# Two joints of a two-block transformer kernel: the first norm and projection, and the turn behind the second output projection

## The chip, the core and the metric

The kernel runs as one program on one NeuronCore of a Trainium2 chip. The engines used are TensorE (PE in the rows, with its weight loads as PEld), VectorE (DVE), ScalarE (ACT), GpSimdE (POOL), and the DMA queues that SyncE (SP) and ScalarE issue on. The metric is device time of one execution in microseconds (us), the median of several runs.

## The reference, cut to what matters

A first block of two layers and a second block of one layer work on 512 tokens of 1024 features in float32. The lines that bear on the change are the two norms with the products behind them:

```
n = rmsnorm(h, attn_norm[l])                     # first block, layer 0: h is the input x
proj = n @ w_in[l]                               # 1024 -> 2560 columns
...
y = hybrid_mixer(modulate(rms_norm(x, pre_norm_mix), sh1, sc1), ...)    # ends in mixed @ w_out_2
x = x + (1 + g1) * rms_norm(y, post_norm_mix)
h = modulate(rms_norm(x, pre_norm_mlp), sh2, sc2)
y = square(relu(h @ w_ff1)) @ w_ff2
```

## The kernel before

Every large product is made of three matmuls: an operand is split into a rounded high part and the rest, a low part, and the kernel adds high by high, high by low and low by high. Weights are split in quarters of 1024 columns: ACT writes the high part (`w_hi`, line 961), POOL the low part (`w_lo`, line 897, four pieces a quarter), into a ring of four quarters. The order of every engine's work is written out by hand, one stream per engine; semaphores join the streams. PSUM has eight banks; `bank_plan` says which bank each result takes, and a bank can be written again when its reader has counted it free.

**The beginning.** ACT's queue loads the whole table of constants (identity, rotation, masks: 1418 columns) and the gains of the first norm; SP's queue loads the first quarter of the first weights, the four token tiles of x, the three other quarters, then small tables and the next weights. PE turns x from tokens by features into features by tokens with 32 transposes (lines 2383 and 2388): token tile t, feature tile f goes to bank f, columns t. The transposed gains (`cols0`, line 2379) come before the last token tile. DVE copies each bank to `h` (line 1596); ACT makes the high part `n_hi` from `h` times the gain (line 1023), with the splits of the weight quarters 1 to 3 between them; DVE makes the low part `n_lo` from `h` (`raw_lo`, line 1560). The 1/rms factor is applied later, to the results. The first product (`vs`, by token tiles, 24 matmuls a quarter, lines 2254 to 2256) writes banks 0 to 3, which held x's feature tiles 0 to 3. It waits for all four banks before its first matmul, and for two feature tiles of `n_lo` a quarter.

The squares for the norm are ACT's (line 984), DVE adds them up (line 1541), PE sums them over the partitions (`norm_sums`, line 2267) between the tiles of the third quarter, ACT takes the root, DVE the reciprocal, and PE spreads it (`spread`, line 2289) in the fourth quarter. `angles` on DVE, after about 70 us, is the first to wait for the constants beyond the identity.

**Behind the second output projection.** For each token tile t: DVE adds the two halves of the product (`y_add`, line 2109), POOL multiplies by a gain (`row_gains`, line 905), ACT squares, DVE makes the new rows of x (`new_rows`, line 2122, two halves), ACT squares those, DVE adds eps (`rows_eps`, line 2127), ACT takes the root, and DVE makes a diagonal matrix of 1/rms (`row_factor`, lines 2131 and 2132). PE then multiplies the rows by the diagonal matrix (`scaled_columns`, line 2895), which scales and turns them at once: 6 feature tiles a token tile, the last two feature tiles later. ACT makes `n_hi` and a full copy of each feature tile (lines 1463 and 1465), DVE the low part (line 1556), and the product `ff1` begins. Between its gains POOL makes the low parts of the first two quarters of `ff1`'s weights.

Of the kernel before, what the change touches and what calls it, by code (L numbers as in the profile page):

```python
# [19 lines left out]
F32 = mybir.dt.float32  # L20
# [265 lines left out]
def bank_plan(st):  # L286
    b = Banks()
    b.ffn = {}
    b.take("cols0", 7)
    for f in range(DT):  # L290
        b.take(("x", f), f)

# [178 lines left out]
def build(nc, a):  # L471
# [7 lines left out]
    with ExitStack() as ctx:  # L479
# [55 lines left out]
        ada_in, ada_used = sem("ada_in"), sem("ada_used")  # L535
        consts_in, pos_in = sem("consts_in"), sem("pos_in")
        x_in = [sem(f"x_in{t}") for t in range(NT)]
# [157 lines left out]
        def _(sp):  # L695
# [89 lines left out]
            load_first(2, landed[0])  # L785
            load_first(3, landed[0])
            for name, (at, k) in ROWS0.items():
                if name != "attn_norm":
                    sp.dma_start(rows[0][at:at + k, :], row_view(name)).then_inc(gains_in, 16)
# [83 lines left out]
        def _(pool):  # L873
# [33 lines left out]
            def gains_and_weights():  # L907

                g = STR["ff1", 0].g0
                for half in range(2):  # L910
                    emptied(pool, ("pg1_row", half))
                row_gains(0, 3)
                lo(g, g + 1, g - 3, range(0, 2))
                row_gains(3, 5)
                lo(g, g + 1, g - 3, range(2, 4))
                row_gains(5, 6)
                lo(g + 1, g + 2, g - 2, range(0, 2))
                row_gains(6, 8)
                lo(g + 1, g + 2, g - 2, range(2, 4))

# [25 lines left out]
        def _(act):  # L946
            act.dma_start(const[:, :], a["consts"]).then_inc(consts_in, 16)
            act.dma_start(rows[0][0:DEPTH * DT, :], row_view("attn_norm")).then_inc(gain_in, 16)
# [91 lines left out]
            for l in range(DEPTH):  # L1040
                g0 = STR["vs", l].g0
                if l == 0:
                    ensure(g0 + 1)
                    emptied(act, "cols0")
                    for f in range(DT):
                        if f in (3, 5, 7):
                            ensure(g0 + f // 2 + 1)
                        raw_hi(("attn", 0), f, (free[f], BK["x", f][1] + 1))
                    squares(("attn", l), lambda f: h[:, f, :], lambda f: (free[f], BK["x", f][1] + 1))
                ensure(g0 + 4)  # L1050
# [470 lines left out]
        def _(dve):  # L1521
# [72 lines left out]
            emptied(dve, "cols0")  # L1594
            for f in range(DT):
                dve.tensor_copy(h[:, f, :], filled(dve, ("x", f))[:, :]).then_inc(free[f], 1)
                if f >= 1:
                    emptied(dve, ("x", f - 1))
                    raw_lo(("attn", 0), f - 1)
            emptied(dve, ("x", DT - 1))  # L1600
            raw_lo(("attn", 0), DT - 1)

# [544 lines left out]
            y_add(3, 1)  # L2147
            new_rows(2)
            row_factor(1)
            new_rows(3, (0,))  # L2150
            rows_eps(2)
            new_rows(3, (1,))
            rows_eps(3)
# [84 lines left out]
        def _(pe):  # L2238
# [95 lines left out]
            def tokens(keys, g0, raw=None, beside=None):  # L2334

                outs = [bank(key) for key in keys]
                for q in range(4):
                    wh, wl = quarter(g0 + q)
                    if raw is not None:
                        for k in (2 * q, 2 * q + 1):  # L2340
                            pe.wait_ge(rawlo_ready, RAW[raw] + k + 1)
                    for t in range(NT):
                        for k in (2 * q, 2 * q + 1):
                            c = (k % 2) * S
                            last = product(outs[t][:, :], n_hi[:, k, t * P:(t + 1) * P], n_lo[:, k, t * P:(t + 1) * P],
                                           wh[:, c:c + S], wl[:, c:c + S], k == 0, k == DT - 1)
                        if t == NT - 1:
                            last.then_inc(quarter_done, 1)
                        if beside is not None:
                            beside(q, t)  # L2350
# [21 lines left out]

            pe.wait_ge(consts_in, 16)
            outs = [bank(("x", f)) for f in range(DT - 1)]
            for t in range(NT):
                if t == NT - 1:
                    k = DEPTH * DT
# [3 lines left out]
                pe.wait_ge(x_in[t], 16)  # L2381
                for f in range(DT - 1):
                    last = pe.transpose(outs[f][:, t * P:(t + 1) * P], xin[:, t, f * P:(f + 1) * P], ident)
                    if t == NT - 1:
                        last.then_inc(full[f], 1)
            out = bank(("x", DT - 1))
            for t in range(NT):
                last = pe.transpose(out[:, t * P:(t + 1) * P], xin[:, t, D - P:D], ident)
            last.then_inc(full[DT - 1], 1)
            pe.wait_ge(ones_set, 4)  # L2390
# [21 lines left out]
            for l in range(DEPTH):  # L2412

                def beside_values(q, t):
                    if (q, t) == ((2, 1) if l == 0 else (1, NT - 1)):
                        norm_sums(("attn", l))
                    if (q, t) == ((3, 0) if l == 0 else (2, 1)):
                        spread(("attn", l))
# [483 lines left out]
            for t in range(NT):  # L2902
                pe.wait_ge(diag_ready, t + 1)
                for f in range(DT - 2):
                    scaled_columns(t, f)
# [69 lines left out]
```

## Time and profile before

| | us |
|---|---|
| median of 3 runs (lowest, highest) | 1839.47 (1838.89, 1842.81) |
| profiled execution, its own time | 1840.33 |
| span of that execution, first to last instruction | 1838.6 |
| PE busy | 1788.3 |

Times in the rows count from the start of the span. PE is the busiest engine by far; a wait is worth looking at where PE stands still or runs slowly. A row of the timeline gives start, duration, engine, line, operation, output and inputs, the count when equal instructions were merged, and in brackets the idle time before it with what ended it. Matmuls overlap, so the distance of two starts is their price, not the duration of one. A float32 product of 128x128 that is no transpose stands in the trace as two matmuls.

### The profile page before, as it was taken

Reading aid. Unit: us, or ns where it says so; the run is one execution under the profiler, and the core shown is the slowest. Engines: PE = TensorE matmul, PEld = TensorE weight load, DVE = VectorE, ACT = ScalarE, POOL = GpSimd, SP = SyncE. Lnnn points to the kernel's source line nnn. Section 1 sums busy time; section 2 is a strip of 40 time slices with the busy share of each in tenths; the row PEclk is TensorE's granted clock in tenths of the full one; section 3 lists DMA queues with packets and bytes.
Section 4 is the critical chain, followed back from the end, with each engine's and each line's share of the span. In section 5 each row is a group of like instructions: output and inputs, shape, how many; then the busy total and the mean of one; then the engine's idle time right before and its main releaser. Section 6 shows DMA issues by size and latency. Waiting matters only on the chain. (4 is left out here: it accounts for less than half of the span.)

```text
span 1838.6 us, 25389 instructions
## 1 busy us (share of the span) xinstructions
PE 1788.3 (97%) x8577; PEld 1433.6 (78%) x8577; DVE 1020.2 (55%) x1782; ACT 764.5 (42%) x1262; POOL 921.9 (50%) x1174
## 2 busy tenths in 40 slices
PE   7999999999999999999999999998999999999998
PEld 6777888888887876788888888876666778888886
DVE  4777656666656337666666655633476552222224
ACT  4434533333334334453333333475466652322222
POOL 5543446555465553265554655356211655555555
PEclk9999999999999999999999999999999999999999
DMA  7221224433423221134334432314101122222221
GB/s 251 93 92 47 81 69 160 148 135 127 148 92 115 92 92 47 47 103 145 129 137 148 160 114 67 117 34 175 46 1 47 46 70 96 109 91 91 91 92 47
DMA packets 102023, 183.51 MB, mean 100 GB/s; under 512 B 6794, under 2 KB 66748, under 8 KB 99900
## 3 DMA queue, kind: packets, MB, share of 16 engines
q1 hardware_dynamic: 101772, 181.80, 28.0%
q8 instruction: 44, 0.72, 0.2%
q10 hardware_dynamic: 176, 0.73, 0.1%
q14 instruction: 31, 0.25, 0.0%
HBM read 180.42 MB, written 2.10 MB: 99 GB/s over the span
## 5 line engine op out<-in xcount | busy, mean ns | idle before, releaser
L897 POOL TENSOR_TENSOR w_lo<-raw,w_hi 128x256 fp32r<-128x256 f32 (+1 forms) x1148 | 898.3, 818 | 897.4 <-ACT w_hi L961 897.4
L2254 PE MATMUL ps<-n_hi,w_hi 128*128 128x512 f32 x1368 | 544.2, 398 | 10.8 <-issue 3.8
L2256 PE MATMUL ps<-n_hi,w_lo 128*128 128x512 f32 x1368 | 534.6, 391 | 0.0
L2255 PE MATMUL ps<-n_lo,w_hi 128*128 128x512 f32 x1368 | 534.4, 391 | 0.0
L961 ACT ACTIVATE w_hi<-raw 128x1024 fp32r<-128x1024 f32 (+2 forms) x331 | 306.9, 936 | 355.6 <-PE ps L2256 218.1
L2254 PEld LDWEIGHTS ps<-n_hi,w_hi 128*128 128x128 f32 x1368 | 257.3, 188 | 68.5 <-issue 10.6
L2255 PEld LDWEIGHTS ps<-n_lo,w_hi 128*128 128x128 f32 x1368 | 257.5, 188 | 54.8 <-issue 2.6
L2256 PEld LDWEIGHTS ps<-n_hi,w_lo 128*128 128x128 f32 x1368 | 257.1, 188 | 55.2
L2254 PE MATMUL ps<-x_hi,w_hi 128*128 128x512 f32 x416 | 167.2, 402 | 0.1
L1884 DVE TENSOR_TENSOR ps<-ps,sq 128x512 f32<-128x512 f32 x88 | 61.3, 699 | 184.0 <-PE ps L2256 181.7
L2256 PE MATMUL ps<-x_hi,w_lo 128*128 128x512 f32 x416 | 162.3, 390 | 0.0
L2255 PE MATMUL ps<-x_lo,w_hi 128*128 128x512 f32 x416 | 162.1, 390 | 0.0
L1166 ACT ACTIVATE zc<-ps,cpar 128x512 f32<-128x512 f32 x88 | 68.3, 777 | 202.1 <-DVE ps L1884 202.1
L1905 DVE TENSOR_TENSOR h<-h,ps 128x512 f32<-128x512 f32 x176 | 111.3, 679 | 64.7 <-PE ps L2256 64.7
L2254 PE MATMUL ps<-w_hi,n_hi 128*128 128x512 f32 x224 | 91.8, 410 | 7.8 <-issue 3.7
L2254 PEld LDWEIGHTS ps<-x_hi,w_hi 128*128 128x128 f32 x416 | 78.1, 188 | 23.4 <-DVE h L1905 6.4
L2180 DVE TENSOR_TENSOR zy<-zy,ps 128x512 f32<-128x512 f32 x56 | 38.2, 687 | 100.6 <-PE ps L2256 100.6
L2256 PEld LDWEIGHTS ps<-x_hi,w_lo 128*128 128x128 f32 x416 | 78.1, 188 | 16.8
L2255 PEld LDWEIGHTS ps<-x_lo,w_hi 128*128 128x128 f32 x416 | 78.2, 188 | 15.4 <-issue 0.5
L2254 PE MATMUL ps<-w_hi,x_hi 128*128 128x512 f32 x224 | 87.3, 390 | 1.2 <-DVE zy L2180 1.2
L2255 PE MATMUL ps<-w_lo,n_hi 128*128 128x512 f32 x224 | 88.1, 393 | 0.0
L2256 PE MATMUL ps<-w_hi,n_lo 128*128 128x512 f32 x224 | 88.0, 393 | 0.0
(317 smaller groups left out, 2248.7 us busy)
## 6 DMA issues: line engine op xcount, KB each, us to landing
raw<-in_w_up SPq DMA_DIRECT2D x44, 1024.0 KB, 6.7
raw<-in_w_ff SPq DMA_DIRECT2D x32, 1024.0 KB, 6.1
raw<-in_w_in SPq DMA_DIRECT2D x26, 1024.0 KB, 7.1
zb<-in_ada_w SPq DMA_DIRECT2D x16, 1536.0 KB, 8.0
raw<-in_w_down SPq DMA_DIRECT2D x44, 512.0 KB, 4.2
raw<-in_w_out SPq DMA_DIRECT2D x12, 1024.0 KB, 6.8
raw<-in_w_in SPq DMA_DIRECT2D x4, 512.0 KB, 9.6
za<-in_x SPq DMA_DIRECT2D x4, 512.0 KB, 7.4
```

Source lines behind the costliest of these rows:

```text
L897: last = pool.tensor_tensor(part[0], part[1], part[2], ALU.subtract)
L961: act.activation(split_quarter(st.kind, w_hi, g % 4, q), raw_quarter(st.kind, raw[st.index % 2], q), ACT.Copy).then_inc(whi_ready, 1)
L1166: act.activation(rb[t], ps[t][:, :], ACT.Identity, bias=cpar[:, 4 * t + 3:4 * t + 4], scale=cpar[:, 4 * t + 2:4 * t + 3]).then_inc(conv_be ...
L1884: dve.tensor_tensor(ps[t][:, :], ps[t][:, :], factor, ALU.mult).then_inc(up_scaled, 1)
L1905: dve.tensor_tensor(h[:, m, :], h[:, m, :], ps[4 + m % 4][:, :], ALU.add)\
L2180: dve.tensor_tensor(y_token[t][half], y_token[t][half], ps[4 + t][:, :], ALU.add)\
L2254: pe.matmul(out, l_hi, r_hi, start=start, stop=False)
L2255: pe.matmul(out, l_hi, r_lo, start=False, stop=False)
L2256: return pe.matmul(out, l_lo, r_hi, start=False, stop=stop)
```

## The change

At the beginning, the table of constants is split: the identity alone (128 columns) is loaded on ACT's queue, the other 1290 columns on SP's queue behind the first weights. The feature tiles of x take other banks: tiles 4 to 7 the banks 0 to 3, tiles 0 to 3 the banks 4 to 7. For tiles 0 to 3 ACT makes `n_hi`, and DVE `n_lo`, straight from the bank; their copy to `h` goes to ACT, behind the last `n_hi`. DVE copies tiles 4 to 7 between its first low parts. The first product waits for each bank at its own first use. The transposed gains come after the first token tile. `norm_sums` moves by two tiles (from quarter 2, tile 1 to tile 3), `spread` from quarter 3, tile 0 to tile 2.

Behind the second output projection DVE's order changes, POOL waits for all new rows before the last two low-part pieces, and PE takes feature tiles 0 and 1 of the token tiles 2 and 3 ahead of the rest.

```diff
-    b.take("cols0", 7)
+    b.take("cols0", 3)
     for f in range(DT):
-        b.take(("x", f), f)
+        b.take(("x", f), (f + 4) % 8)
...
             load_first(3, landed[0])
+            sp.dma_start(const[:, P:NCONST], a["consts"][:, P:NCONST]).then_inc(consts_in, 16)
...
                 row_gains(6, 8)
+                pool.wait_ge(rows_set, 2 * NT)
                 lo(g + 1, g + 2, g - 2, range(2, 4))
...
-            act.dma_start(const[:, :], a["consts"]).then_inc(consts_in, 16)
+            act.dma_start(const[:, 0:P], a["consts"][:, 0:P]).then_inc(ident_in, 16)
...
-                        raw_hi(("attn", 0), f, (free[f], BK["x", f][1] + 1))
-                    squares(("attn", l), lambda f: h[:, f, :], lambda f: (free[f], BK["x", f][1] + 1))
+                        if f < HT:
+                            act.activation(n_hi[:, f, :], filled(act, ("x", f))[:, :], ACT.Copy,
+                                           scale=raw_gain(("attn", 0), f)).then_inc(rawhi_ready, 1)
+                        else:
+                            raw_hi(("attn", 0), f, (freed(("x", f)), BK["x", f][1] + 1))
+                    for f in range(HT):
+                        act.wait_ge(rawlo_ready, f + 1)
+                        act.activation(h[:, f, :], ps[BK["x", f][0]][:, :], ACT.Copy).then_inc(freed(("x", f)), 1)
+                    squares(("attn", l), lambda f: h[:, f, :], lambda f: (freed(("x", f)), BK["x", f][1] + 1))
...
-            for f in range(DT):
-                dve.tensor_copy(h[:, f, :], filled(dve, ("x", f))[:, :]).then_inc(free[f], 1)
-                if f >= 1:
-                    emptied(dve, ("x", f - 1))
-                    raw_lo(("attn", 0), f - 1)
-            emptied(dve, ("x", DT - 1))
-            raw_lo(("attn", 0), DT - 1)
+            def x_copy(f):
+                dve.tensor_copy(h[:, f, :], filled(dve, ("x", f))[:, :]).then_inc(freed(("x", f)), 1)
+
+            def first_lo(f):
+                dve.wait_ge(rawhi_ready, f + 1)
+                dve.scalar_tensor_tensor(n_lo[:, f, :], ps[BK["x", f][0]][:, :], raw_gain(("attn", 0), f),
+                                         n_hi.bitcast(F32)[:, f, :], ALU.mult, ALU.subtract).then_inc(rawlo_ready, 1)
+
+            x_copy(4)
+            first_lo(0)
+            first_lo(1)
...
             new_rows(2)
+            rows_eps(2)
             row_factor(1)
-            new_rows(3, (0,))
-            rows_eps(2)
-            new_rows(3, (1,))
+            new_rows(3)
             rows_eps(3)
...
-                outs = [bank(key) for key in keys]
+                outs = [ps[BK[key][0]] for key in keys]
...
                     for t in range(NT):
+                        if q == 0:
+                            bank(keys[t])
...
-            pe.wait_ge(consts_in, 16)
-            outs = [bank(("x", f)) for f in range(DT - 1)]
+            pe.wait_ge(ident_in, 16)
             for t in range(NT):
-                if t == NT - 1:
+                if t == 1:
...
-                for f in range(DT - 1):
-                    last = pe.transpose(outs[f][:, t * P:(t + 1) * P], xin[:, t, f * P:(f + 1) * P], ident)
+                for f in (4, 0, 1, 5, 2, 6, 3):
+                    out = bank(("x", f)) if t == 0 else ps[BK["x", f][0]]
+                    last = pe.transpose(out[:, t * P:(t + 1) * P], xin[:, t, f * P:(f + 1) * P], ident)
...
-                    if (q, t) == ((2, 1) if l == 0 else (1, NT - 1)):
+                    if (q, t) == ((2, NT - 1) if l == 0 else (1, NT - 1)):
                         norm_sums(("attn", l))
-                    if (q, t) == ((3, 0) if l == 0 else (2, 1)):
+                    if (q, t) == ((3, 2) if l == 0 else (2, 1)):
                         spread(("attn", l))
...
                 pe.wait_ge(diag_ready, t + 1)
-                for f in range(DT - 2):
+                for f in range(DT - 2 if t < 2 else 2):
+                    scaled_columns(t, f)
+            for f in range(2, DT - 2):
+                for t in (2, 3):
                     scaled_columns(t, f)
```

On DVE, the beginning of the program stood so before:

```order
L1593 COPY cols<-ps 128x16
L1596 COPY h<-ps 128x512 x2
L1560 SCALAR_TENSOR_TENSOR n_lo<-h,cols,n_hi 128x512
L1596 COPY h<-ps 128x512
L1560 SCALAR_TENSOR_TENSOR n_lo<-h,cols,n_hi 128x512
L1596 COPY h<-ps 128x512
L1560 SCALAR_TENSOR_TENSOR n_lo<-h,cols,n_hi 128x512
L1596 COPY h<-ps 128x512
```

and stands so now, up to the first sum of the squares:

```order
L1602 COPY cols<-ps 128x16
L1605 COPY h<-ps 128x512
L1609 SCALAR_TENSOR_TENSOR n_lo<-ps,cols,n_hi 128x512 x2
L1605 COPY h<-ps 128x512
L1609 SCALAR_TENSOR_TENSOR n_lo<-ps,cols,n_hi 128x512
L1605 COPY h<-ps 128x512
L1609 SCALAR_TENSOR_TENSOR n_lo<-ps,cols,n_hi 128x512
L1605 COPY h<-ps 128x512
L1569 SCALAR_TENSOR_TENSOR n_lo<-h,cols,n_hi 128x512 x4
L1550 TENSOR_TENSOR ss<-ss,sq 128x512 x7
```

Four of the eight copies left the engine, and the first two low parts stand behind one copy instead of three.

On ACT, the same place stands so now (before, line 1023 read `n_hi<-h,cols` eight times with the same three splits of `w_hi` between, and the squares followed at once):

```order
L1051 ACTIVATE n_hi<-ps,cols 128x512 x3
L963 ACTIVATE w_hi<-raw0 128x1024
L1051 ACTIVATE n_hi<-ps,cols 128x512
L1025 ACTIVATE n_hi<-h,cols 128x512
L963 ACTIVATE w_hi<-raw0 128x1024
L1025 ACTIVATE n_hi<-h,cols 128x512 x2
L963 ACTIVATE w_hi<-raw0 128x1024
L1025 ACTIVATE n_hi<-h,cols 128x512
L1057 ACTIVATE h<-ps 128x512 x4
L986 ACTIVATE ss<-h 128x512
```

Four copies from PSUM came to ACT, between the last high part and the first square.

On PE, the scaled turns of the token tiles 1 to 3 (`zb` holds the rows, `ss` the diagonal matrices) stood so before the first matmul of `ff1`:

```order
L2895 MATMUL ps<-ss,zb 128x128 [waits diag_ready]
L2895 MATMUL ps<-ss,zb 128x128 x5
L2895 MATMUL ps<-ss,zb 128x128 [waits diag_ready]
L2895 MATMUL ps<-ss,zb 128x128 x5
L2895 MATMUL ps<-ss,zb 128x128 [waits diag_ready]
L2895 MATMUL ps<-ss,zb 128x128 x5
```

and stand so now:

```order
L2917 MATMUL ps<-ss,zb 128x128 [waits diag_ready]
L2917 MATMUL ps<-ss,zb 128x128 x5
L2917 MATMUL ps<-ss,zb 128x128 [waits diag_ready]
L2917 MATMUL ps<-ss,zb 128x128
L2917 MATMUL ps<-ss,zb 128x128 [waits diag_ready]
L2917 MATMUL ps<-ss,zb 128x128 x9
```

Four turns of tile 2 moved behind the wait for the last diagonal matrix; the first turn of tile 3, which completes feature tile 0, now follows that wait directly in both, but with four turns fewer in front of it.

## Rows read from the trace of the kernel before

**Rows 1.** The page, part 1 (busy us, share, instructions)
```profile
PE 1788.3 (97%) x8577; PEld 1433.6 (78%) x8577; DVE 1020.2 (55%) x1782; ACT 764.5 (42%) x1262; POOL 921.9 (50%) x1174
```

**Rows 2.** Waits of PE, whole span: us in total, times, longest
```profile
PE ps L2254 <- issue: 7.5, 2, 3.8
PE ps L2895 <- DVE ss L2132: 4.2, 3, 2.7
```

**Rows 3.** Timeline of PE, start: start us, us, engine, line, operation, count
```profile
7.78 4.62 PE L2383 MATMUL ps<-const,za 128*128 128x128 f32 x21 [7.78 <-DMA za<-in_x]
...
12.49 0.98 PE L2383 MATMUL ps<-const,za 128*128 128x128 f32 x7
...
17.58 0.47 PE L2254 MATMUL ps<-w_hi,n_hi 128*128 128x512 f32 x1 [3.67 <-issue]
```

**Rows 4.** Timeline of DVE and ACT, start
```profile
12.93 1.29 DVE L1596 COPY h<-ps 128x512 f32<-128x512 f32 x2 [0.16 <-PE ps L2383]
...
13.71 1.33 ACT L1023 ACTIVATE n_hi<-h,cols 128x512 fp32r<-128x512 f32 x2 [4.71 <-DVE h L1596]
...
15.82 0.74 DVE L1560 SCALAR_TENSOR_TENSOR n_lo<-h,cols,n_hi 128x512 fp32r<-128x512 f32 x1
...
16.48 0.68 DVE L1596 COPY h<-ps 128x512 f32<-128x512 f32 x1
```

**Rows 5.** DMA issues of the first 60 us: KB each, us to landing
```profile
raw<-in_w_in SPq DMA_DIRECT2D x6, 1024.0 KB, 7.5
...
const<-in_consts ACTq DMA_DIRECT2D x1, 709.0 KB, 4.8
```

**Rows 6.** Stretches: busy us of PE, PEld, DVE, ACT, POOL; PEclk, DMA share, GB/s
```profile
7.00:7.50 0.50, 0.00 (x0) 0.00 (x0) 0.00 (x0) 0.50 (x1) 0.00 (x0) 1.00 1.06 434
...
19.00:20.00 1.00, 1.00 (x4) 0.73 (x4) 1.00 (x3) 1.00 (x2) 1.00 (x2) 0.50 1.05 410
22.00:23.00 1.00, 1.00 (x5) 0.77 (x4) 1.00 (x3) 0.84 (x2) 1.00 (x2) 0.79 0.77 201
23.00:33.00 10.00, 10.00 (x45) 8.00 (x43) 9.38 (x9) 6.63 (x11) 9.12 (x9) 1.00 0.54 155
...
1473.00:1474.00 1.00, 1.00 (x7) 1.00 (x7) 0.80 (x3) 0.83 (x4) 0.00 (x0) 0.54 0.06 16
```

**Rows 7.** Timeline, the first norm's squares, their adds and sums
```profile
23.43 0.62 ACT L984 ACTIVATE ss<-h 128x512 f32<-128x512 f32 x1
...
25.08 8.11 DVE L1541 TENSOR_TENSOR ss<-ss,sq 128x512 f32<-128x512 f32 x7
...
33.34 1.02 PE L2267 MATMUL ps<-ones,ss 128*128 128x1 f32 x8 [0.24 <-DVE ss L1541]
```

**Rows 8.** Timeline of SP and ACT: the third set of weights
```profile
33.91 18.61 SPq L707 DMA_DIRECT2D raw<-in_w_in  x4
...
50.05 1.05 ACT L961 ACTIVATE w_hi<-raw 128x1024 fp32r<-128x1024 f32 x1
```

**Rows 9.** Timeline of PE behind the second output projection
```profile
1467.92 1.60 PE L2895 MATMUL ps<-ss,zb 128*128 128x128 f32 x12 [1.22 <-DVE ss L2132]
...
1474.71 3.77 PE L2895 MATMUL ps<-ss,zb 128*128 128x128 f32 x24 [0.23 <-DVE ss L2132]
1479.73 0.47 PE L2254 MATMUL ps<-n_hi,w_hi 128*128 128x512 f32 x1 [1.24 <-DVE n_lo L1556]
```

**Rows 10.** Timeline of DVE, POOL and ACT at the same place
```profile
1468.63 2.92 DVE L2122 SCALAR_TENSOR_TENSOR zb<-za,rstd,zb 128x512 f32<-128x512 f32 x2
...
1469.82 2.31 POOL L897 TENSOR_TENSOR w_lo<-raw,w_hi 128x256 fp32r<-128x256 f32 x2
...
1473.06 0.74 DVE L2122 SCALAR_TENSOR_TENSOR zb<-za,rstd,zb 128x512 f32<-128x512 f32 x1
...
1475.31 0.29 DVE L2132 TENSOR_SCALAR ss<-const,rstd 128x128 f32<-128x128 f32 x1
...
1477.41 0.78 ACT L1463 ACTIVATE n_hi<-ps,more 128x512 fp32r<-128x512 f32 x1 [2.33 <-PE ps L2895]
```

More of the change, by code:

```diff
@@ L535, in build @@
         ada_in, ada_used = sem("ada_in"), sem("ada_used")
-        consts_in, pos_in = sem("consts_in"), sem("pos_in")
+        ident_in, consts_in, pos_in = sem("ident_in"), sem("consts_in"), sem("pos_in")
         x_in = [sem(f"x_in{t}") for t in range(NT)]
@@ L1594, in _ @@
             emptied(dve, "cols0")
-            for f in range(DT):
-                dve.tensor_copy(h[:, f, :], filled(dve, ("x", f))[:, :]).then_inc(free[f], 1)
-                if f >= 1:
-                    emptied(dve, ("x", f - 1))
-                    raw_lo(("attn", 0), f - 1)
-            emptied(dve, ("x", DT - 1))
-            raw_lo(("attn", 0), DT - 1)
+            def x_copy(f):
[7 more added lines that the diff above has]
+            first_lo(1)
+            x_copy(5)
+            first_lo(2)
+            x_copy(6)
+            first_lo(3)
+            x_copy(7)
+            for f in range(HT, DT):
+                emptied(dve, ("x", f))
+                raw_lo(("attn", 0), f)
             def angles():
@@ L2381, in _ @@
                 pe.wait_ge(x_in[t], 16)
-                for f in range(DT - 1):
-                    last = pe.transpose(outs[f][:, t * P:(t + 1) * P], xin[:, t, f * P:(f + 1) * P], ident)
+                for f in (4, 0, 1, 5, 2, 6, 3):
+                    out = bank(("x", f)) if t == 0 else ps[BK["x", f][0]]
+                    last = pe.transpose(out[:, t * P:(t + 1) * P], xin[:, t, f * P:(f + 1) * P], ident)
                     if t == NT - 1:
-                        last.then_inc(full[f], 1)
+                        last.then_inc(full[BK["x", f][0]], 1)
             out = bank(("x", DT - 1))
@@ L2388, in _ @@
                 last = pe.transpose(out[:, t * P:(t + 1) * P], xin[:, t, D - P:D], ident)
-            last.then_inc(full[DT - 1], 1)
+            last.then_inc(full[BK["x", DT - 1][0]], 1)
             pe.wait_ge(ones_set, 4)
```

## The prediction, made before the changed kernel had run

> **What bounds the kernel now.** I read the page first: PE is busy for 97% of the span [rows 1], so time can be won only where PE stands still or runs slowly. The waits of PE name two such places that the change touches: PE waits twice, 7.5 us together, before products of line 2254 with nothing behind them that the view can name, and three times, 4.2 us together, before the scaled turns [rows 2]. Then I read the timeline at both places and the clock of the stretches.
>
> At the start, PE has nothing until x lands at 7.78. It turns 21 tiles in 4.62 us, 0.22 us each, then 7 in 0.98 us, 0.14 each, and stands still for 3.67 us before the first product at 17.58 [rows 3]. What ended that wait is read from the order of the code: the product waits for all of the first four banks, and DVE's fourth copy (16.48 + 0.68 = 17.16) is the last to free one [rows 4]; 17.58 is 0.42 us behind its end. Then the granted clock is at its lower level, 1.2 GHz, from 19.0 until 22.42: in the stretch 22 to 23 it is 0.79, so (1 - 0.79)/0.5 = 0.42 us of it are at half [rows 6].
>
> **The first joint, part by part.** *The table of constants.* 709 KB go on ACT's queue beside the first weights and x [rows 5]. Only 128 of 1418 columns stay there, 64 KB; the other 645 KB now queue behind x. At 434 GB/s [rows 6] that is 660,000 / 434,000 = 1.5 us of transfer in front of x's first tile. The bounds are 0, if one queue alone cannot fill the engines in the first 3 us, and 1.5. I take 1.3, near the upper end, since the transfers share a rate that is already reached before x lands. x lands at 6.5. The issue on SP costs no path: what queues behind it is small tables, and the next weights (priced below as a rival).
>
> *The turns.* 21 of them at 0.22 us from 6.5, and the gains' turn of about 0.2 us now among them: the last token tile begins at 11.3. If the faster rate comes earlier, that tile's own landing bounds it: three more 512 KB tiles at 434 GB/s are 3.6 us, 10.1. I take 11.2, before 12.49: 1.3 us.
>
> *From the last token tile to the first product*, before 17.58 - 12.49 = 5.09 us. Now: a first reader starts 12.93 - 12.49 = 0.44 behind that tile's start [rows 3, 4]. Feature tile 0 is second in the new order, so ACT starts at 0.44 + 0.14 = 0.58, and two high parts take 1.33 [rows 4]: 1.91. DVE's first low part starts 0.12 behind the first high part, at 1.40; one takes 0.66 from start to start (15.82 to 16.48), so the second starts at 2.06 and ends at 2.80. With 0.42 to PE: 3.2 us. The banks are no limit: tile 4 is copied before the first low part, and tiles 5 to 7 are wanted one by one, each 6 matmuls later. DVE reading PSUM instead of SBUF is not in the trace for this operation; its copies from PSUM take 0.68 where its low parts take 0.74 [rows 4], so I take no difference, bounds -0.1 and +0.3 us each. The first product starts at 11.2 + 3.2 = 14.4 instead of 17.58: **3.2 us**, bounds 1.7 (nothing from the table) and 4.5.
>
> POOL's low part of weight quarter 1 becomes the tightest neighbour: ACT's split starts about 2.5 us behind the last token tile's start and takes 1.05 (the size of row 50.05 [rows 8]), and four pieces at the 1.155 us of a row beside DVE (2.31 for two [rows 10]) end 8.2 us behind it, at 19.4. PE wants it after 24 matmuls. In a full stretch 45 matmuls stand in 10 us, one of them cut by its edge [rows 6], 10/44 = 0.227 us each; 24 take 5.5 us, so PE wants it at 19.9. It is hidden by 0.5 us; if pieces run longer, that is lost one for one, at most about 1 us.
>
> *The clock.* Before, PE did 1.4 us of products after 3.67 us of standing still and then fell to half for 3.42 us, which costs half of it, 1.7 us. Now it stands still for 14.4 - (11.2 + 11 turns at 0.14 = 12.7) = 1.7 us. I take it that the clock then stays: **1.7 us**, bounds 0 and 1.7.
>
> The Trainium skill (TensorE: Matmul & The Clock Gate, Part 4) says that a transpose does not count as work for the clock's release. By that rule the products would begin at 1.2 GHz, and this term would be 0. The trace disagrees: with nothing but transposes run, their price fell from 0.22 to 0.14 us [rows 3].
>
> *The norm.* Four copies come to ACT between the high parts and the squares. The eight high parts cost 0.67 each (1.33 for two [rows 4]) and the three splits 1.05 [rows 8]: 8.5 us from 11.8, so 20.3; four copies, priced as high parts, until 23.0, where before the first square came at 23.43 [rows 7]. DVE's seven adds started 1.65 behind it, held by the last low part, and took 8.11 us. DVE is free earlier now: from 23.6 they end at 31.7 at the old pace, and at 28.8 if POOL pauses (a DVE operation with two inputs in SBUF takes 0.74 us alone and 1.46 beside POOL [rows 10]). PE reaches the sums, two tiles later, at 14.4 + 72 matmuls at 0.227 = 30.8. Before it waited 0.24 us there [rows 7]. I take no difference, bounds +0.2 and -1. At the old place PE would come 12 matmuls, 2.7 us, earlier and wait. The root and the spread have 3 tiles, 4.1 us, between the sums and the new place, as before 3.
>
> First joint: 3.2 + 1.7 + 0 = 4.9 us. It is carried on: what follows is fed by engines that wait for PE or for each other.
>
> **The second joint.** DVE's two row updates of tile 2 take 2.92 us while POOL's low parts run; one without them takes 0.74 [rows 10]. POOL now waits for all new rows, so they cost about 2.2 (the first is still beside a gain), 0.7 less. But `rows_eps(2)` now stands before the second diagonal and waits for an ACT square of the first half, and the last two diagonals meet POOL's pieces, which moved to them. The last diagonal ended at 1475.60 [rows 10]; I take between 0 and 0.4 us earlier, 0.2.
>
> What the turns' order gives: before, ACT began on feature tile 0 at 1477.41, 1.81 us after that diagonal, because turns of tile 2 stood in front at 3.77/24 = 0.157 us a matmul [rows 9]. Now one turn, two matmuls, 0.31 us, and two hops of about 0.1: 0.5 us. That is 1.3 earlier. `ff1` starts 2.32 us behind ACT's start (1477.41 to 1479.73), now 1475.9 + 2.3 = 1478.2. Until then PE has 18 matmuls left: at 1.60/12 = 0.133 us they end at 1478.3, at half clock at 1480.7. The clock fell at 1473.1 before (0.54 in that stretch [rows 6]). PE is as thinly used now, so a fall somewhere here is to be expected again, and its place shifts. I take **1.2 us**, bounds -0.9 and +1.7. POOL's two pieces end by 1473.0 + 2.3 = 1475.3, 2.9 us before PE needs them: hidden.
>
> **Sum.** 4.9 + 1.2 = 6.1 us. The profiled execution took 1840.33 itself, which gives 1834.2; it lies 0.9 above the median of the runs, and against that median, 1839.47, the forecast is 1833.4.
>
> **Rivals.** *Half clock at the first products* (the turns and the pause before them leave PE at 1.2 GHz for 3.4 us): 1.7 us lost, 1835.1. For it: it was so at 19.0. Against: the pause is less than half as long. The Trainium skill's rule on transposes, above, would make this case. *The second joint gives nothing*, because the 18 matmuls run at half clock and hold `ff1` back: 1839.5 - 4.9 = 1834.6. For it: the clock fell here before. *Both*: 1836.3. *The table's move does not bring x forward*, because SP's queue alone starts slowly: 1.3 us lost, 1834.7. *Slower*: SP now issues one more transfer, 0.5 us, before the third weights. Their issue stood at 33.91 and they take 7.5 us to land [rows 5, 8], so 41.9. ACT wants them at 50.05 - 4.9 = 45.2, and waits in order, with the results of the u products queued behind it. If the long queue held the landing beyond 45.2, each us is one lost; from 51.3 all 6.1 are gone, and at 56 the kernel takes 1844. Against it: 3.3 us of room, and no more bytes in all.
>
> **Chances.** Forecast, 1831.5 to 1835.0 with its own bounds: 0.54, the table's rival with it 0.07. Half clock at the start 0.15; second joint nothing 0.11; both 0.06; slower 0.03; nothing seen here 0.04. A measurement of this kernel cannot tell 0.2% (3.7 us, 1835.8) from no change. All but the last three are faster by more, less the tails: 0.81; the same 0.15; slower 0.04. The range is 1830.5 to 1837: its lower end is the upper bounds of both joints (4.5 + 1.7 + 1.7 + 0.2 = 8.1, and 0.9 of scatter), the upper end takes in both half clocks.
>
> **What would show it.** Right: x's first turn near 6.5, the first product near 14.4 and no stretch at 0.50 behind it; everything behind the first product near 5 us sooner, from 40 us to the end; ACT's first high part behind the second joint 0.5 us after the last diagonal, and `ff1` 1.2 us sooner relative to the end of the second output projection. Wrong: a first product later than 16, PE waiting for the low part of quarter 1 or for the sums by over 1 us, or a gain at 40 that is gone by 90.

## The result, and the profile after

The median went from 1838.89 us (1838.22 to 1842.81) to **1829.94 us** (1829.05 to 1831.95), five runs each: ratio 0.9949, 95% interval 0.9936 to 0.9963. That is 8.95 us faster, where 6.1 had been forecast (counted from 1839.47); the time lies 0.56 us below the range. The profiled execution of the changed kernel took 1829.05 us.

The page of the changed kernel, its first lines, which answer to [rows 1]:

```profile
span 1827.0 us, 25406 instructions
...
PE 1783.6 (98%) x8577; PEld 1430.2 (78%) x8577; DVE 1017.7 (56%) x1778; ACT 765.8 (42%) x1266; POOL 922.8 (51%) x1174
```

PE has the same 8577 instructions and is busy 4.7 us less; the span is 11.6 us shorter, so the other 6.9 us are time in which PE stood still. The waits of PE in the changed kernel (us in total, times, longest):

```profile
PE ps L2274 <- issue: 4.3, 3, 3.7
PE ps L2917 <- DVE ss L2153: 4.3, 3, 2.3
```

Against [rows 2], the two "issue" waits of 7.5 us are three of 4.3: the wait of 3.67 us for the first product has become one of 1.5, and its releaser is now a low part (timeline below). The other of the two, 3.84 us at 1258 us in the second block, is no place that the change touches, although the prediction counted it there; it is still 3.71 us. The three waits before the scaled turns, which the prediction named as its second place, are no shorter: 4.3 us against 4.2. What PE gained in the second joint is the wait for `ff1`, 1.24 us before [rows 9] and 0.35 now, and turns at full clock.

**The beginning.** Timeline of PE in the changed kernel, columns as in [rows 3]:

```profile
6.57 1.73 PE L2405 MATMUL ps<-const,za 128*128 128x128 f32 x7 [6.57 <-DMA za<-in_x]
...
8.44 3.75 PE L2405 MATMUL ps<-const,za 128*128 128x128 f32 x21
12.03 0.60 PE L2410 MATMUL ps<-const,za 128*128 128x128 f32 x4
14.12 0.47 PE L2274 MATMUL ps<-w_hi,n_hi 128*128 128x512 f32 x1 [1.50 <-DVE n_lo L1609]
...
17.63 0.39 PE L2274 MATMUL ps<-w_hi,n_hi 128*128 128x512 f32 x1
...
59.27 0.54 PE L2422 MATMUL ps<-const,zb 88*128 88x88 f32 x5
...
60.93 0.47 PE L2274 MATMUL ps<-w_hi,n_hi 128*128 128x512 f32 x1 [0.24 <-DVE cols L1654]
```

The same places in the kernel before, where [rows 3] end:

```profile
22.69 0.40 PE L2254 MATMUL ps<-w_hi,n_hi 128*128 128x512 f32 x1
...
64.88 0.54 PE L2400 MATMUL ps<-const,zb 88*128 88x88 f32 x5
...
68.20 0.47 PE L2254 MATMUL ps<-w_hi,n_hi 128*128 128x512 f32 x1 [1.90 <-DVE zd L1637]
```

The last row is a wait of PE that the prediction had passed over: 1.90 us in front of the value product, the second product by token tiles. It is 0.24 now. Both kernels run the same number of matmuls, so equal places can be subtracted. The rows at 17.63 and 22.69 are the 16th matmul of the first product. Timeline of ACT and DVE at the beginning of the changed kernel, answering to [rows 4] and [rows 7]:

```profile
11.74 1.84 ACT L1051 ACTIVATE n_hi<-ps,cols 128x512 fp32r<-128x512 f32 x3 [4.18 <-PE ps L2405]
12.46 1.41 DVE L1609 SCALAR_TENSOR_TENSOR n_lo<-ps,cols,n_hi 128x512 fp32r<-128x512 f32 x2
...
19.34 2.05 ACT L1057 ACTIVATE h<-ps 128x512 f32<-128x512 f32 x4
21.24 0.66 ACT L986 ACTIVATE ss<-h 128x512 f32<-128x512 f32 x1
22.46 7.37 DVE L1550 TENSOR_TENSOR ss<-ss,sq 128x512 f32<-128x512 f32 x7 [1.02 <-ACT sq L986]
30.55 0.95 PE L2287 MATMUL ps<-ones,ss 128*128 128x1 f32 x8
44.45 1.05 ACT L963 ACTIVATE w_hi<-raw 128x1024 fp32r<-128x1024 f32 x1
```

**Behind the second output projection.** All engines of the changed kernel, from the gains' turns on (the same turns began at 1465.66 before):

```profile
1456.01 1.03 PE L2803 MATMUL ps<-const,more 128*128 128x128 f32 x8
...
1458.95 1.27 POOL L906 TENSOR_TENSOR za<-zy,rotF 128x512 f32<-128x512 f32 x1 [0.82 <-DVE zy L2130]
1458.98 2.45 DVE L2143 SCALAR_TENSOR_TENSOR zb<-za,rstd,zb 128x512 f32<-128x512 f32 x2
...
1462.21 1.42 DVE L2143 SCALAR_TENSOR_TENSOR zb<-za,rstd,zb 128x512 f32<-128x512 f32 x2
...
1465.00 0.29 DVE L2153 TENSOR_SCALAR ss<-const,rstd 128x128 f32<-128x128 f32 x1
...
1465.87 0.78 ACT L1472 ACTIVATE n_hi<-ps,more 128x512 fp32r<-128x512 f32 x1 [1.10 <-PE ps L2917]
...
1468.18 0.47 PE L2274 MATMUL ps<-n_hi,w_hi 128*128 128x512 f32 x1 [0.35 <-DVE n_lo L1565]
```

Measured from the gains' turns, the last diagonal ends at 1465.29 - 1456.01 = 9.28 us against 1475.60 - 1465.66 = 9.94 [rows 10], ACT begins at 9.86 against 11.75, and `ff1` at 12.17 against 14.07 [rows 9].

The two profiled executions differ by 11.6 us in span:

| stretch, by PE's starts | gain, us | forecast |
|---|---|---|
| up to the first product (17.58, 14.12) | 3.46 | 3.2 |
| its first 15 matmuls (5.11 long, 3.51) | 1.60 | 1.7 |
| from there to the parameters' turns (64.88, 59.27) | 0.55 | 0 |
| those turns, to the value product (3.32 long, 1.66) | 1.66 | - |
| from there to the gains' turns (1397.46 long, 1395.08) | 2.38 | 0 |
| the second joint (14.07 long, 12.17) | 1.90 | 1.2 |

The fifth stretch holds one place that the change touches: at 590 us the first product of layer 1 calls the same helper, and PE's wait in front of it fell from 0.62 to 0.35 us. The rest of its gain is the clock: up to 1247 us of the kernel before the lead of equal matmuls stays between 7.1 and 7.5 us, and then moves only around stretches at 1.2 GHz. Here is a stretch of the second block before, and nearly the same instructions after, in the columns of [rows 6]. Before:

```profile
1316.00:1323.00 7.00, 7.00 (x26) 4.08 (x25) 3.13 (x10) 2.03 (x8) 1.70 (x3) 0.51 0.01 2
```

After, with the first products ahead of it:

```profile
14.00:24.00 10.00, 9.88 (x44) 8.21 (x45) 8.87 (x11) 9.56 (x16) 9.39 (x11) 1.00 0.98 323
...
1306.00:1313.00 7.00, 5.51 (x32) 3.38 (x30) 5.05 (x16) 4.10 (x11) 2.90 (x4) 1.00 0.01 2
```

At 1.2 GHz the kernel before fell about 3 us further behind there: by the starts of equal matmuls the changed kernel is 7.4 us ahead in front of that stretch and 10.5 behind it; other stretches of this kind gave some back. The first of the two rows after shows the first products at full clock. Without this clock 9.4 us are left, 0.8 of them the clock again (at the second joint, below); the medians differ by 8.95.

### The profile page after: what moved, and what is told of

It is laid out like the page before. It is cut to its first block and busy times, and to the rows that moved or that the text cites. A ratio compares the mean times of both kernels' runs of the same rounds, so it can differ in the third digit from the quotient of the medians.

```text
span 1827.0 us, 25406 instructions
## 1 busy us (share of the span) xinstructions
PE 1783.6 (98%) x8577; PEld 1430.2 (78%) x8577; DVE 1017.7 (56%) x1778; ACT 765.8 (42%) x1266; POOL 922.8 (51%) x1174
```

## The experiments

Theory: the gain is the first product's (by code and clock), the second joint's, and a pause at the value product that the prediction did not see. Rivals: the extra is the norm's; or it is the clock alone, at places that the change does not touch. The kernel before was timed again beside each group of four variants, in the order below: medians 1839.54, 1838.15 and 1839.76.

**The bank waits alone, in the kernel before.** `tokens()` asks for each bank at its first use, as the changed kernel does:

```diff
-                outs = [bank(key) for key in keys]
+                outs = [ps[BK[key][0]] for key in keys]
...
+                        if q == 0:
+                            bank(keys[t])
```

> The kernel before with one part of the change alone: the product by token tiles waits for each bank at its first use. Theory A (the part of the gain that the forecast missed is this wait, in the value product of layer 0, whose banks 0 to 3 held the transposed parameters): PE's pause of 1.94 us at 66 us shrinks to 0.3 to 0.5 us, 1.5 us gained there; at the start the first product waits for DVE's second low part (end 16.56) and not for the fourth copy (17.16), so it starts near 16.9, 0.7 us gained; together 2.2 us, about 1836.7. Theory B (the missed part came from fewer stretches at half clock): the pause at 66 us stays at 1.9 us, only 0.7 us is gained, about 1838.2.

Measured: 1835.82 us, ratio 0.9985 (0.9972 to 0.9998). Timeline of PE in this kernel:

```profile
16.80 0.47 PE L2254 MATMUL ps<-w_hi,n_hi 128*128 128x512 f32 x1 [2.90 <-DVE n_lo L1560]
...
33.11 1.02 PE L2267 MATMUL ps<-ones,ss 128*128 128x1 f32 x8 [2.43 <-DVE ss L1541]
...
66.31 0.47 PE L2254 MATMUL ps<-w_hi,n_hi 128*128 128x512 f32 x1 [0.24 <-DVE cols L1633]
...
1460.08 1.03 PE L2783 MATMUL ps<-const,more 128*128 128x128 f32 x8
...
1473.33 0.47 PE L2254 MATMUL ps<-n_hi,w_hi 128*128 128x512 f32 x1 [1.24 <-DVE n_lo L1556]
```

The same kernel's clock over the first products:

```profile
14.00:24.00 10.00, 7.20 (x32) 5.98 (x33) 9.47 (x15) 8.48 (x13) 6.33 (x6) 1.00 1.04 338
```

The first product starts 0.78 earlier, and the granted clock stays full. But PE then comes to the norm's sums 2.2 us too early (2.43 us of waiting against 0.24 [rows 7]): what the beginning gave is taken back there. The pause at the value product fell from 1.90 to 0.24 us with this edit alone. Equal matmuls are then 2.0 us ahead, and stay so up to 1247 us; that fits the 2.2 us expected. The medians differ by more, 3.7 us; what the profiled execution gained beyond the 2.0 came behind that point, with fewer stretches at 1.2 GHz. The old second joint stands here without such a stretch: 1473.33 - 1460.08 = 13.25 us.

**The value product's banks up front again, in the changed kernel:**

```diff
                 outs = [ps[BK[key][0]] for key in keys]
+                if keys[0][:2] == ("va", 0):
+                    for key in keys:
+                        bank(key)
```

> The changed kernel, but the value product of layer 0 waits for its four banks before its first matmul, as before. Theory A: all is equal up to 60 us, then PE stands still for 1.9 us instead of 0.3 us, and the kernel is 1.5 us slower than the changed one, about 1831.4. Theory B: no difference beyond the scatter of half-clock stretches, about 1829.9, and PE's pause at 60 us stays short.

Measured: 1830.33 us (1829.47 to 1831.36), ratio 0.9949 (0.9933 to 0.9964). Timeline of PE:

```profile
62.66 0.47 PE L2274 MATMUL ps<-w_hi,n_hi 128*128 128x512 f32 x1 [1.81 <-DVE zd L1658]
```

The pause is back, with its old releaser: 1.81 us against 0.24. This is the term that was not forecast. The total cannot show it: 1.5 us had been expected there, and the medians differ by 0.4, less than the executions of one kernel do.

**The first product's banks up front again,** the same edit with `("vs", 0)`:

> The changed kernel, but the first product waits for its four banks before its first matmul, as before. The last of them is freed by DVE's copy of feature tile 7, which ends at 16.98: the first product starts near 17.4 instead of 14.1, 3.3 us later, and PE's pause before it is 4.8 us instead of 1.5. If the pause is what brought PE to half clock in the kernel before, a stretch of about 3.4 us at 1.2 GHz comes back behind it and costs 1.7 us more: 1834.9. If the clock does not follow the pause: 1833.2, and no half clock before 30 us.

Measured: 1833.52 us (1832.48 to 1838.23), ratio 0.9973 (0.9962 to 0.9985). Timeline of PE:

```profile
17.53 0.76 PE L2274 MATMUL ps<-w_hi,n_hi 128*128 128x512 f32 x1 [4.78 <-POOL w_lo L898]
...
23.05 0.39 PE L2274 MATMUL ps<-w_hi,n_hi 128*128 128x512 f32 x1
```

Its clock, 1.00 up to 15.0 and then:

```profile
15.00:21.00 6.00, 3.47 (x8) 2.81 (x9) 6.00 (x8) 6.00 (x11) 6.00 (x8) 0.50 1.07 372
```

Waiting for four banks in the new order costs 3.4 us of waiting and 2.0 of clock: the 15 matmuls take 5.52 instead of 3.51. The releaser that the view names, a `w_lo`, had ended at 10.11; what came last by the order of the code was the fourth bank, which a copy of DVE freed, 0.42 us ahead of the product as in the kernel before:

```profile
16.42 0.69 DVE L1605 COPY h<-ps 128x512 f32<-128x512 f32 x1
```

The 5.4 us are all there at the value product (66.34 against 60.93); the median lies only 3.6 above the changed kernel's, nearer to the expectation without a fall of the clock, and the trace shows that fall all the same. So the single bank waits are what makes the new order of turns and copies pay. The clock at the first product goes with the pause in front of it: it fell in both profiles with the four banks up front (3.67 and 4.78 us of pause) and in none of the other twelve. How long the pause is does not decide it alone, as the norm's sums show: a wait of 2.43 us there had full clock behind it (the kernel with the bank waits alone, 31 to 36 us), one of 2.00 us a fall (two experiments on).

**The whole table of constants on ACT's queue again:**

```diff
-            sp.dma_start(const[:, P:NCONST], a["consts"][:, P:NCONST]).then_inc(consts_in, 16)
...
-            act.dma_start(const[:, 0:P], a["consts"][:, 0:P]).then_inc(ident_in, 16)
+            act.dma_start(const[:, :], a["consts"]).then_inc(consts_in, 16)
```

> The changed kernel with the whole table of constants on ScalarE's queue again. If the table stood in front of x by its bytes: x's first turn at 7.8 instead of 6.6 us, the first product 1.2 us later, 15.3, and 1.2 us slower in all, about 1831.1. If what counts is when the last token tile is turned and the turns get faster earlier with x late: under 0.6 us, about 1830.4.

Measured: 1828.28 us (1827.31 to 1831.59), ratio 0.9943 (0.9923 to 0.9962). Timeline of PE:

```profile
7.81 1.73 PE L2404 MATMUL ps<-const,za 128*128 128x128 f32 x7 [7.81 <-DMA za<-in_x]
...
15.83 0.47 PE L2273 MATMUL ps<-w_hi,n_hi 128*128 128x512 f32 x1 [1.32 <-DVE n_lo L1608]
```

x is back at its old landing and the first product 1.71 us later than in the changed kernel, so the table's term is real in the trace. The median doesn't follow (1831.1 or 1830.4 had been expected), which by itself would say that the table is worth nothing. In the trace this kernel is still 1.7 us behind the changed one where the second block's stretches at 1.2 GHz begin (about 1250 us); what turns it round comes there: its profiled execution had a mean clock of 0.997, the changed kernel's 0.995.

**The norm's sums and spread at their old place:**

```diff
-                    if (q, t) == ((2, NT - 1) if l == 0 else (1, NT - 1)):
+                    if (q, t) == ((2, 1) if l == 0 else (1, NT - 1)):
...
-                    if (q, t) == ((3, 2) if l == 0 else (2, 1)):
+                    if (q, t) == ((3, 0) if l == 0 else (2, 1)):
```

> The changed kernel with the sums of the first norm at their old place (quarter 2, tile 1) and the spread at its old place. Theory: the move by two tiles hides a wait. DVE's last add of the squares ends at 29.83 in the changed kernel; at the old place PE comes near 27.8, so it waits 2.0 us there and everything behind is 2.0 us later, about 1831.9 with the same clock. Rival, as the forecast priced it (no difference from the norm): the wait stays under 0.3 us.

Measured: 1831.94 us (1830.08 to 1834.35), ratio 0.9962 (0.9948 to 0.9977). Timeline of PE:

```profile
29.42 1.02 PE L2287 MATMUL ps<-ones,ss 128*128 128x1 f32 x8 [2.00 <-DVE ss L1550]
```

Its clock behind that wait:

```profile
30.00:31.00 1.00, 1.00 (x7) 0.92 (x7) 0.00 (x0) 0.99 (x2) 1.00 (x2) 0.79 0.47 107
31.00:34.00 3.00, 3.00 (x8) 2.32 (x7) 0.18 (x1) 0.18 (x1) 3.00 (x6) 0.50 0.38 83
```

PE waits 2.0 us for the sums, as expected, and then runs 3.4 us at 1.2 GHz (0.42 of the first row, and the second), 1.7 lost: 3.7 us in all. The wait is the move's; the fall of the clock is what this one execution shows behind it. The stretch around it gained only 0.55 against the kernel before (in the table); once the beginning is early, the move is worth 2.0, and 3.7 with the clock. The median stands 3.9 to 4.8 us above those of the three kernels below, which were timed beside it, and 2.0 to 2.9 above the two medians of the changed kernel.

**The old second joint, and two of its parts.** The first undoes all three edits, the second PE's order, the third POOL's wait (`- pool.wait_ge(rows_set, 2 * NT)`):

```diff
-                for f in range(DT - 2 if t < 2 else 2):
-                    scaled_columns(t, f)
-            for f in range(2, DT - 2):
-                for t in (2, 3):
+                for f in range(DT - 2):
                     scaled_columns(t, f)
```

> The changed kernel with all three edits behind the second output projection undone (DVE's order, POOL's wait, PE's order of the turns). From the gains' turns (line 2803) to the first product of ff1 the kernel before took 14.07 us with a stretch at half clock in it, the changed one 12.17 us without one. If the edits are worth the difference: 14.1 us again, 1.9 us slower. If part of it was the clock: without a half-clock stretch there about 13.2 us, 1.1 us slower.

> The changed kernel with PE's order of the turns alone undone. The forecast gives the order nearly all of the second joint: ScalarE's first high part comes 1.3 us later behind the last diagonal matrix (1.8 us instead of 0.58), so 13.3 to 13.5 us from the gains' turns to ff1. Rival (DVE's order and POOL's wait give the gain): under 0.5 us, 12.2 to 12.6 us.

> The changed kernel without POOL's wait for the new rows. The row updates of token tile 2 take 2.9 us again instead of 2.45, the later ones are free, and the last two diagonal matrices do not meet POOL's pieces: the last diagonal ends 0.2 to 0.5 us later, 12.4 to 12.7 us from the gains' turns to ff1. Rival (the wait is worth the 0.66 us by which the last diagonal came earlier): 12.8 us.

Measured: 1827.99 us (ratio 0.9947, 0.9931 to 0.9964), 1827.17 (0.9938, 0.9921 to 0.9955) and 1828.06 (0.9942, 0.9925 to 0.9959). By these medians no part of the second joint is worth anything. The stage itself, from the gains' turns to `ff1`, took 14.88, 14.26 and 12.63 us against 12.17. The first is beyond the 14.1 expected; it ran at 1.2 GHz from 5.8 to 12.7 us behind the gains' turns. Timeline of PE with the old order of turns:

```profile
1453.04 1.04 PE L2803 MATMUL ps<-const,more 128*128 128x128 f32 x8
...
1467.30 0.56 PE L2274 MATMUL ps<-n_hi,w_hi 128*128 128x512 f32 x1 [0.22 <-DVE n_lo L1565]
```

and its clock:

```profile
1461.00:1467.00 6.00, 5.41 (x24) 5.19 (x24) 2.69 (x6) 2.71 (x7) 1.14 (x2) 0.50 0.00 0
```

So 14.26 is the old order and a stretch at 1.2 GHz together, beyond the 13.3 to 13.5 expected. Another kernel separates them: with the first product's banks up front the second joint is the changed one, and it fell to 1.2 GHz at nearly the same place (7.5 us behind the gains' turns, 7.6 here) for as long:

```profile
1466.00:1472.00 6.00, 5.32 (x26) 5.26 (x25) 3.68 (x9) 4.42 (x8) 1.28 (x2) 0.50 0.00 0
```

Its stage took 1471.89 - 1458.18 = 13.71 us: PE's order is worth 0.55 there. POOL's wait is seen cleanly, at full clock. Without it, DVE beside POOL's two pieces (1461.46 to 1463.76):

```profile
1460.26 2.92 DVE L2142 SCALAR_TENSOR_TENSOR zb<-za,rstd,zb 128x512 f32<-128x512 f32 x2
```

With it the two row updates took 2.45 us, so 0.47 was saved, and the stage shows 0.46. The rest of the 2.45 is POOL's gain, which ran until 1460.22; two updates with POOL at rest take 1.42. The Trainium skill (SBUF — State Buffer, "Who interferes with whom") says that a VectorE instruction with both inputs in SBUF is held back by a GpSimd instruction that reads SBUF; the trace agrees, with 2.45 against 1.42.

At full clock the three edits can be told apart, since the kernel with the bank waits alone has the old joint and this one all but POOL's wait. Behind the gains' turns the last diagonal ends at 9.94 us with the old joint, at 9.73 with the new orders, and at 9.28 with POOL's wait too; ACT begins 0.98, 0.58 and 0.58 us behind it (1471.00, 1467.61 and 1465.87). So POOL's wait gives 0.45 us, DVE's order 0.21 and PE's order 0.40, together 1.06 of the 13.25 - 12.17 = 1.08. With the old joint:

```profile
1469.73 0.29 DVE L2132 TENSOR_SCALAR ss<-const,rstd 128x128 f32<-128x128 f32 x1
...
1471.00 0.78 ACT L1463 ACTIVATE n_hi<-ps,more 128x512 fp32r<-128x512 f32 x1 [1.50 <-PE ps L2897]
```

**The changed kernel again, and three variants of the beginning.** By feature tile: the first quarter runs all four token tiles on its first feature tile before the second, so that it needs one low part to begin, and DVE's copies go in front of the later low parts. x first: two token tiles are issued before the first weights. Both: the two together.

```diff
-            load_first(0, first_in[0])
             for t in range(NT):
+                if t == 2:
+                    load_first(0, first_in[0])
                 sp.dma_start(xin[:, t, :], a["x"][0, t * P:(t + 1) * P, :]).then_inc(x_in[t], 16)
...
             x_copy(4)
             first_lo(0)
-            first_lo(1)
             x_copy(5)
-            first_lo(2)
             x_copy(6)
-            first_lo(3)
             x_copy(7)
+            first_lo(1)
+            first_lo(2)
+            first_lo(3)
```

> The changed kernel itself, unaltered, beside the three variants below and on the same chip. First product 13.5 to 14.3 us, the value product's pause 0.5 us, gain against the kernel before in the same call 8 to 10 us, of which about 9.2 us are in the stages (3.5 start, 1.6 clock behind it, 0.6 norm, 1.65 value product, 1.9 second joint) and the rest is half-clock stretches that fall differently.

> The changed kernel, with the first weight quarter taken feature tile by feature tile: PE multiplies tile 0 into all four banks, then tile 1; DVE's order becomes copy 4, low part 0, copies 5 to 7, low parts 1 to 3. The first product then needs one low part, not two: it starts 0.66 us earlier behind the turn of the last token tile (about 2.5 us instead of 3.1), and everything behind is 0.6 us earlier. Rival: the low part of weight quarter 1 on POOL is the next limit (ready about 18.5, wanted at 18.9), so that less than 0.3 us is left at 30 us.

> The changed kernel, with the first two token tiles of x ahead of the first weight quarter on SyncE's queue. x's first turn at 5.1 to 5.4 instead of 6.3 to 6.6 us. If PE's turns bound the start, the first product comes up to 1.2 us earlier; if the landing of the last token tile bounds it (its bytes stand behind as many others as before), 0.3 to 0.6 us. The first weights land 1.2 us later, with about 3 us to spare.

> Both of these edits: first product 0.9 to 1.3 us earlier than in the changed kernel, and about 1 us less in all (1.8 us less against a measured scatter of the median of about 1 us could not be told from it by the total alone, so the starts in the trace decide). Rival: POOL's low part of quarter 1 takes it back behind the first quarter, under 0.5 us left at 30 us.

Measured, in this order: 1829.00 us (1826.61 to 1832.68; ratio 0.9944, 0.9931 to 0.9957), 1827.58 (0.9933, 0.9920 to 0.9946), 1826.61 (1824.96 to 1829.87; 0.9928, 0.9917 to 0.9940) and 1828.38 (0.9933, 0.9918 to 0.9947). The first product began at 14.11, 13.50, 12.77 and 12.77. Timeline of PE with x first:

```profile
4.76 1.76 PE L2406 MATMUL ps<-const,za 128*128 128x128 f32 x7 [4.76 <-DMA const<-in_consts]
...
12.77 0.47 PE L2275 MATMUL ps<-w_hi,n_hi 128*128 128x512 f32 x1 [1.53 <-POOL w_lo L899]
```

These starts scatter from execution to execution, though. In the second run of the changed kernel x landed 0.48 us earlier, and the first product began at the same time:

```profile
7.96 4.72 PE L2405 MATMUL ps<-const,za 128*128 128x128 f32 x21
12.49 0.62 PE L2410 MATMUL ps<-const,za 128*128 128x128 f32 x4
14.11 0.47 PE L2274 MATMUL ps<-w_hi,n_hi 128*128 128x512 f32 x1 [1.00 <-DVE n_lo L1609]
```

The 21 turns took 4.53 us from start to start here and 3.59 in the first run. In each execution the price of a turn falls from 0.21 to 0.11 us, at a turn that differs, while the granted clock reads 1.00 throughout; what makes it fall is not shown. In seven executions of this beginning (these two, and the kernels that differ only behind it) the first product began between 13.50 and 14.30.

x first brings it forward to 12.77, 0.7 to 1.5 us, and keeps about that to the value product (59.57, against 60.30 to 61.11 in five of the seven, which have the changed kernel's norm and value product). Then POOL's low part of the first weights, which now land behind two tiles of x, is what PE waits for (3 us to spare had been expected), so asking for one low part less adds nothing to it. By feature tile alone, the start of 13.50 is no earlier than the earliest of the seven. Counted from the first turn of the last token tile it came after 2.46 us, against 2.86 and 3.11 in the two runs of the changed kernel, so the low part left out is worth 0.4 to 0.65; at the value product (60.46) nothing of it can be told from the scatter. Each variant's median is below the changed kernel's; the intervals overlap, so only the trace shows x first to be the better kernel.

## Why the prediction was wrong, point by point

The sum of 6.1 us was too small; the direction and the named mechanisms held.

- **The step that failed** is the last part of "from the last token tile to the first product", where the banks' waits were weighed for the first product alone ("tiles 5 to 7 are wanted one by one"). The edit is in a helper that the value product calls too. Its banks 0 to 3 held turned parameters, the last of them copied out by DVE, and PE stood 1.9 us for that copy in the waits of before. The prediction put this wait at nothing. The kernel before with only that edit lost the pause (1.90 to 0.24 us), and the changed kernel without it got it back (1.81): 1.6 us, beyond every term of the sum. With it the forecast would have been 7.7.
- *x and the turns.* Forecast 6.5 for x and 11.2 for the last token tile; x came at 6.57 and the tile's first turn at 11.26. With the whole table x came at 7.81. The mechanism is right; that both numbers were met so closely is partly luck, for in the other executions of this beginning x came between 6.09 and 6.79 and the tile between 10.64 and 11.40.
- *To the first product.* Forecast 3.2 us, took 14.12 - 11.26 = 2.86: DVE's first low part came 1.20 behind the tile's start (1.40 forecast), two took 1.41, and PE followed in 0.25 (0.42 forecast). Low parts from PSUM cost no more, as assumed. Quarter 1's low part held nothing up: PE has no wait from 14.12 to the sums.
- *The clock.* Forecast 1.7, came 1.60, with full clock over the first products. The rival with 1.2 GHz there did not come true. The Trainium skill (TensorE: Matmul & The Clock Gate, Part 4) says that turns do not count towards releasing the clock; here turns were all that PE had done, and the products behind them ran at full clock. The prediction's own evidence against the page is weaker than it reads: its 0.14 us is a duration shared out, from start to start the later turns cost (13.31 - 12.49)/7 = 0.12, and the granted clock was 1.00 before the first turn already [rows 6], so no row shows a release.
- *The norm.* Forecast 0 with bounds +0.2 and -1; it was 0.55. ACT's high parts and splits took 7.60 us (11.74 to 19.34) and not 8.5, its four copies 2.05, 0.51 each and not 0.67, so the squares began at 21.24 and the adds ended at 29.83, before PE asked. The move of the sums was priced right in kind: without it PE waits 2.0 us, and loses the clock besides, which had not been priced.
- *The second joint.* Forecast 1.2, was 1.90. The prediction's two terms, 0.2 and 1.3, make 1.5, and it took less for a clock that might fall. ACT's start behind the last diagonal went as worked out (0.58 us, 0.5 forecast). The last diagonal came 0.66 earlier where 0.2 was taken, and the half-clock stretch that was expected again did not come in this execution, so PE's 18 matmuls were no bound: PE waited 0.35 us for DVE. At full clock in both, the code's part is 13.25 - 12.17 = 1.08; the other 0.82 is the clock. So both terms were mis-sized: the 1.3 for PE's order came from rows that were partly at 1.2 GHz, and at full clock the order gives 0.40; the diagonal's 0.66 made up for part of it.
- *Third weights.* ACT split the quarter of [rows 8] at 44.45, 5.6 us sooner than before, just as early as PE was: the slower rival had no part.
- *Carried on.* True: 5.61 us ahead at the parameters' turns, and nothing given back later.

What stays open: why the clock falls where it does in one execution and not in another, and why the price of a turn falls. One profiled execution for each kernel cannot tell.

## What to carry to other kernels

When an edit changes a helper, list every place that calls it and read the wait of each in the trace of before; a cause found at one call is likely to stand at another. Price a move against the schedule that the other parts of the change leave: the stretch with the norm's sums gained half a us against the kernel before, and once the beginning was early, putting them back cost 2.0 us of waiting. Where the scatter of a whole kernel exceeds the effect, compare the starts of equal instructions at the ends of the stage, name the granted clock of both, and ask how far that stage scatters in other executions of the same code. A price read from a stretch at 1.2 GHz holds for that clock alone.

## What the runs showed of the hardware that was not expected

- One kernel's own executions scatter by more than these stages are worth: the kernel before took 1836.29 to 1842.64 us in 20 runs on one chip. At least part of it is where PE falls to 1.2 GHz: 7 us at 0.51 in one execution, at 1.00 for the same instructions in another.
- Pauses in front of the first product and the clock behind them: 1.50 and 2.90 us of standing still, clock full throughout; 3.67 us, a fall to 1.2 GHz 1.4 us after the products had begun [rows 6]; 4.78 us, a fall in the middle of the pause that lasted over 6 us.
- The same stretch at 1.2 GHz can be nearly free: in the second run of the changed kernel it came at the second joint, from 5.9 to 9.3 us behind the gains' turns, around PE's waits for DVE's diagonals, and the stage took 12.27 us against 12.17. With the same joint and a longer stretch, from 7.5 to 14.3 us, it took 13.71 (the kernel with the first product's banks up front). The two kernels with the old order of turns took 2.1 and 2.7 us longer than 12.17, the old order's own cost included.
